# Order of TensorE's work in an attention group: both score pairs behind the second transposes

### What does this kernel compute?

```python
# for the branches "selected" (s) and "window" (w), 16 heads of 64, 4 groups of keys
s = einsum('bqgrd,bkgd->bgrqk', q, k) - slopes * distance
p = masked_softmax(s, causal)
o_branch = einsum('bgrqk,bkgd->bqgrd', p, v)
o = gate_c * o_c + gate_s * o_s + gate_w * o_w
y = (o * silu(z)) @ w_out
```

### Which lines change?

In each group the second transposes are issued ahead of the score products 2g+3, which so stand right ahead of the score products 2g+4. The order of the other engines, all waits and all buffers stay as they are.

```diff
                 turn(2 * g)
                 if g:
                     values(g - 1)
+                turn(2 * g + 1)
                 scores(2 * g + 3)
-                turn(2 * g + 1)
                 if 2 * g + 4 < PAIRS:
                     scores(2 * g + 4)
```

### What does the profiler show before the change?

How to read it: one execution, slowest core, us unless ns; L and a number is a source line. 1 busy time by engine, 2 the same in 40 slices (tenths; PEclk the granted TensorE clock), 3 DMA queues, 4 the chain that set the end, 5 groups by cost and what they waited for, 6 DMA issues and landing times.

```text
span 1261.6 us, 20780 instructions
## 1 busy us (share of the span) xinstructions
PE 1222.3 (97%) x7578; PEld 970.9 (77%) x7578; DVE 725.9 (58%) x1075; ACT 405.7 (32%) x836; POOL 877.3 (70%) x868
## 2 busy tenths in 40 slices
PE   7999999999999999999999999999999999999996
PEld 5678898778887788878878888765567787778884
DVE  5977674679589411187737427366673559922223
ACT  4076646343301033310320012467772202231112
POOL 7767531877799867698967727569877774567772
PEclk9999999999999999999999999999999999999998
DMA  6322200343335543344669312200005479523331
GB/s 210 101 67 76 59 4 1 92 141 100 95 88 174 159 125 96 96 123 136 184 217 279 94 34 76 75 10 18 10 2 178 164 202 283 174 73 97 100 93 74
DMA packets 86721, 138.18 MB, mean 110 GB/s; under 512 B 16403, under 2 KB 34416, under 8 KB 85616
## 3 DMA queue, kind: packets, MB, share of 16 engines
q1 hardware_dynamic: 48384, 88.10, 24.0%
q10 hardware_dynamic: 38256, 48.97, 12.1%
HBM read 119.19 MB, written 20.91 MB: 111 GB/s over the span
## 4 chain that ended last, share of the span: by engine, by line
PE 77%; POOL 12%; DVE 6%; ACT 2%; issue 2%; DMA 0%; DVEq 0%; ACTq 0%; POOLq 0%
PE ps L418 21%; PE ps L420 20%; PE ps L419 20%; POOL wl L1571 4%; POOL bigB L1635 4%; POOL wh L1569 3%; PE ps L598 2%; PE ps L803 1%; PE ps L909 1%; PE ps L877 1%; DVE bigB L1725 1%; PE ps L588 1%; PE ps L897 1%; PE ps L1006 1%; PE ps L1004 1%
## 5 line engine op out<-in xcount | busy, mean ns | idle before, releaser
L1571 POOL TENSOR_TENSOR wl<-raw,wh 128x512 fp32r<-128x512 f32 x336 | 493.7, 1469 | 26.9
L1569 POOL CAST wh<-raw 128x512 fp32r<-128x512 f32 x336 | 260.5, 775 | 280.2 <-PE ps L420 237.7
L418 PE MATMUL ps<-uH,wh 128*128 128x512 f32 x664 | 263.1, 396 | 1.6 <-DVE uL L1674 1.3
L419 PE MATMUL ps<-uL,wh 128*128 128x512 f32 x664 | 258.6, 389 | 0.0
L420 PE MATMUL ps<-uH,wl 128*128 128x512 f32 x664 | 258.5, 389 | 0.0
L418 PEld LDWEIGHTS ps<-uH,wh 128*128 128x128 f32 x664 | 124.8, 188 | 30.6 <-issue 2.7
L419 PEld LDWEIGHTS ps<-uL,wh 128*128 128x128 f32 x664 | 124.9, 188 | 26.8 <-issue 1.7
L420 PEld LDWEIGHTS ps<-uH,wl 128*128 128x128 f32 x664 | 124.7, 188 | 26.2
L418 PE MATMUL ps<-ffH,wh 128*128 128x512 f32 x256 | 101.2, 395 | 4.3 <-POOL wl L1571 4.3
L419 PE MATMUL ps<-ffL,wh 128*128 128x512 f32 x256 | 99.8, 390 | 0.0
L420 PE MATMUL ps<-ffH,wl 128*128 128x512 f32 x256 | 99.7, 390 | 0.0
(11 more groups left out here) (396 smaller groups left out, 2227.8 us busy)
## 6 DMA issues: line engine op xcount, KB each, us to landing
raw<-wstream SPq DMA_DIRECT2D x336, 256.0 KB, 2.7
b_powers_scratch<-bigB ACTq DMA_DIRECT2D x4, 1024.0 KB, 4.8
c_powers_scratch<-bigB ACTq DMA_DIRECT2D x8, 512.0 KB, 4.2
lags_scratch<-lag_rows_scratch ACTq DMA_DIRECT2D x8, 512.0 KB, 8.5
bigB<-b_powers_scratch ACTq DMA_DIRECT2D x4, 1024.0 KB, 7.8
bigB<-lags_scratch ACTq DMA_DIRECT2D x4, 1024.0 KB, 6.8
bigB<-c_powers_scratch ACTq DMA_DIRECT2D x4, 1024.0 KB, 9.9
hT<-x ACTq DMA_DIRECT2D x4, 512.0 KB, 7.4
```

The source lines that it names most:

```text
L418: pe.matmul(out, lh, rh, start=first, stop=False)
L419: pe.matmul(out, lh, rl, start=False, stop=False)
L1569: pool.tensor_copy(wh[:, j, :], raw[:, j, :]).then_inc(half_lead, 1)
L1571: pool.tensor_tensor(wl[:, j, :], raw[:, j, :], wh[:, j, :].bitcast(f32), ALU.subtract).then_inc(half_split, 1)
```

### How long did it take before?

| what | value |
|---|---|
| median of 3 runs | 1263.64 us |
| profiled execution, its own time | 1263.41 us |
| its span | 1261.6 us |
| mean granted TensorE clock | 0.995 |
| PE busy | 1222.3 us (97%) |
| GpSimd busy | 877.3 us (70%) |
| L877, score products | 45.3 us, x256 |
| L897, transposes | 44.1 us, x320 |
| L909, value products | 38.0 us, x256 |

### Faster or slower?

Run time went up by 1.3%.

| | before | after |
|---|---|---|
| median | 1263.68 us (1262.23 to 1264.74) | 1279.24 us (1278.1 to 1279.55) |
| ratio, 95% interval | | 1.0127 (1.0115 to 1.0138) |
| span of the profiled execution | 1261.6 us | 1277.5 us |
| mean granted TensorE clock | 0.995 | 0.996 |

The change costs 15.6 us.

The account below looks back on a forecast made before the run. TensorE with its new stall (8.5 us a group) and a tighter loop through GpSimd's weighing (8.4 to about 9 us) were to bound it: 8.8 to 9 us against 8.05, about 13 us over 15 groups, so 1276 us, range 1266 to 1285.

Parts of the forecast that it names:

- The stall's size: Between TensorE's neighbouring score pairs: waiting for VectorE's reads costs 0.85 us before the first half, 0.25 us before the second, 1.1 us a group.
- A gain from fewer changes between kinds of product: In TensorE's group: one change between kinds of product less gives back perhaps 0.1 us.
- Slack ahead of it: In the attention loop: TensorE needs 7.49 us a group, GpSimd's weighing sets 8.27 us over most of it; mean near 8.05.
- The tighter loop: Scores 2g+3 wait for weighing 2g+1, not 2g: way back 8.4 us, about 9 us every second group with branch sums.
- The sum: Over 15 groups of the attention loop: 8.8 to 9 us each against 8.05, plus 0.85 us, about 13 us in all.
- The other side: In the loop: costly changes of product kind, stalls falling into GpSimd waits; groups lose 0.3 us each, 1259 us; faster 0.07.

### Why was the prediction right, and where a step was off?

- **Direction and size.** The forecast was 1276 us, 1266 to 1285; it came to 1279.24 us against 1263.68 us, a ratio of 1.0127 (1.0115 to 1.0138). The main cause is the new order of TensorE's work, which sets up two limits of nearly equal length in each group of two heads; the mean group went from 8.04 to 8.99 us. First, with the two score pairs side by side, TensorE stops between them until VectorE has read the earlier pair out of the PSUM banks that the later one overwrites. That is 1.24 us more in a group than before, when ten transposes filled the time. Second, the scores now wait for GpSimd's weighing of one pair later, so the way from a weighing to the next but one is shorter by a pair. Either is nearly enough for the loss. With TensorE's new order kept, but VectorE inverting the sums earlier and GpSimd splitting the branch sums later, TensorE waited for the stall and for nothing of GpSimd's: the kernel took 1275.3 us against 1262.39 us, 12.9 us of the loss of 15.6 us, in groups of 8.74 us (7.50 us and the new stall); the kernel before with the same two edits was not run. With the stall mostly filled by value products instead (waits of 4.0 us in place of 15.0 us) it took 1278.16 us, in groups of 8.60 and 9.23 us.
- **The stall's size.** Put at 1.1 us (0.85 us ahead of the first half, 0.25 us ahead of the second), measured 1.24 us. TensorE's idle rows are 0.85 and 0.20 us, close to the forecast. What was missing: the two halves, each started behind a wait, take longer together than a pair that runs through (0.49 and 1.13 us in their rows, against 1.35 us in the row of a whole pair). And the 7.49 us taken for a group "where nothing holds it up" already held about 0.15 us of the second wait: the second pair took 1.43 us there, and 1.28 us where VectorE had been through ahead of it. So the whole stall is about 1.39 us.
- **A gain from fewer changes between kinds of product.** Put at perhaps 0.1 us a group. No row shows it: the value products take 2.30 us whether scores or transposes follow, the transposes 1.24 us whether scores or value products follow. The change that went away lies where the stall now is, so a small gain could be hidden in the 1.24 us. The Trainium skill, TensorEngine Tiling (Array Packing), Key Properties, states that changing the tiling mode drains TensorE, and the scores use half-height tiles while the transposes use the whole array. No run here parts such a drain from the stall.
- **Slack ahead of it.** The forecast took the mean group before at 8.05 us and TensorE's own at 7.49 us, so that about 0.55 us of any new stall would replace time that GpSimd's weighing held the group up. That held: TensorE's waits for the weighing went from 4.5 to 1.2 us in the loop, and 1.24 us of stall made a group without branch sums 0.7 us longer than the mean of before.
- **The tighter loop.** It was put at 8.4 us, and at about 9 us in every second group, where VectorE also adds the branches. Measured with the stall mostly filled it was 8.60 and 9.23 us. The terms were off both ways: the exponentials of a pair take 2.3 us and not 2.57 us, which counted one of the next pair, and the wait for the inversion is 0.8 us without branch sums and not up to 0.7 us. In the groups with branch sums GpSimd's split of them (0.62 and 1.28 us) stands ahead of the weighing too, and the forecast had only VectorE's additions there.
- **The sum, with some luck.** TensorE alone at 8.5 us and 9 us in every second group average 8.75 us; the forecast took 8.8 to 9 us and gave no reason. The mean was 8.99 us because both figures were low: 8.74 us without branch sums, where the stall is the longer, and 9.2 us with them, where the loop is. So the rounding up, and not the working, covered the difference.
- **What binding side by side means.** A shorter way back put into the kernel before, with no stall between the pairs, took 1271.95 us, 9.6 us more. A stall of 1.5 us put behind the same score pair there, with the way back as long as before, took 1279.41 us, in groups of 8.96 us, so it is a longer stall than the changed kernel's. These costs and the 12.9 us don't add up, as they lie side by side in time, and in each group the longer one counts. With both limits eased in the changed kernel it took 1271.02 us; 8.6 us stayed, as GpSimd's bias tables and split then stood between two weighings (8.40 us a group).
- **The term that was left out.** The sum was 0.85 us for each of 15 groups alike. The first group has no value products ahead of the second transposes, and these need the banks that VectorE is still storing the first transposes from: TensorE waited 1.6 us there, once, and the group lost 2.4 us. With the order of before in that group alone the first value products came 2.4 us sooner and the kernel took 1277.11 us. This and 0.1 us a group more than put down are the 3 us between forecast and time.
- **The other side.** A gain would have needed costly changes of kind and a stall that fits into waits for GpSimd. Those held up a group by 0.55 us, the stall was 1.24 us, and no row shows a cost of the changes of kind.

### What carries over to other kernels?

Work that stands between two users of the same PSUM banks is not in the way there: it covers the reader's time. Before like products are put side by side, take from the timeline how long the reader of the first takes from the product's start to its release (here 2.2 us against 1.3 us of product), and put the difference down as stall, with an allowance for the restart (here 1.24 us came of a difference of 0.9 us), less what the engine waits for anyway. Then look for the next limit before filling the stall, since here the loop was as long as the stalled engine: easing one alone gave about 1 us and 4 us, easing both about 8 us.

### What did the runs show of the hardware and had not been expected?

- The waits go by banks and not by columns. The first half of pair 2g+4 (columns 0 to 127 of banks 2 and 3) and the first half of pair 2g+3 (columns 128 to 511 of the same banks) share no column, and still the one stood 0.85 us for VectorE's read of the other, because the kernel orders them by semaphore. The Trainium skill, PSUM — Partial Sum Buffer, "PSUM bank collisions raise a hardware error", asks for such waits by bank and quadrant and not by address. No run here took that wait away. By the trace it should buy nothing by itself, which is argued and not shown: the second half, which shares columns too, may start only after VectorE's second read, and its start at 897.31 us ended the stall.
- An inversion of 0.17 us sat at the end of a loop 8.6 us long only by its place in VectorE's queue: the last sum that it needs was read out at 898.90 us (898.71 and 0.19), and it ran at 899.72 us, behind the next pair's shift. With it moved ahead of half of that shift, and GpSimd's split of the branch sums moved behind the weighing, the whole kernel took 4 us less; which of the two moves gave how much was not run.
- VectorE did not start on a score pair equally soon in each group: in one group of the kernel after it began 1.38 us behind the pair's start in place of 1.03 us, and TensorE then stood 1.21 us and not 0.85 us ahead of the next pair. What held VectorE up there stays open.
